# Five matmuls instead of six for each k-step of the single projection tiles, with part of the sum finished outside TensorE

## The diff under test

In 56 tiles (16 q, 12 k, 12 v, the twelve gate tiles gd and gw, four y) the tokens are cut at 264 instead of 260. The 264 columns fill bank 0 by three matmuls as before. For the other 256 columns, high x high and high x low become one matmul of 512 columns, whose moving operand is both halves of `act` and which writes the whole of bank 1; low x high is added to the first half of it. The second half is the low part, which is added afterwards: ScalarE copies it out to SBUF, and VectorE adds the first half to it. For the gates VectorE adds it back into PSUM, and tanh and product then run in two pieces each, one slot and two slots later.

```diff
+CUT = 264
+WIDE = TOK - CUT
+def joined(n):
+    kind, _, c = TILES[n]
+    return len(UNITS_OF_TILES[UNIT_OF[n]]) == 1 and (kind[0] in "qkv" or kind in ("gd", "gw") or (kind == "y" and c == 0))
...
+        if joined(n):
+            put(s + 1, "low", n, 0.45)
+            if kind[0] == "g":
+                put(s + 2, "gate", n, 0.8)
...
-        act_hi = sb("act_hi", [P, KT, TOK], F32R)
-        act_lo = sb("act_lo", [P, KT, TOK], F32R)
+        act = sb("act", [P, 2, KT, TOK], F32R)
+        act_hi, act_lo = act[:, 0, :, :], act[:, 1, :, :]
...
+                    if joined(n):
+                        first, end = kt == 0, kt == KT - 1
+                        both = zb[:, 1, :].rearrange("p (a t) -> p a t", a=2)
+                        nc.tensor.matmul(zb[:, 0, 0:CUT], hi[:, w], act_hi[:, kt, 0:CUT], start=first, stop=False)
+                        nc.tensor.matmul(zb[:, 0, 0:CUT], hi[:, w], act_lo[:, kt, 0:CUT], start=False, stop=False)
+                        nc.tensor.matmul(both, hi[:, w], act[:, :, kt, CUT:TOK], start=first, stop=False)
+                        nc.tensor.matmul(zb[:, 0, 0:CUT], lo[:, w], act_hi[:, kt, 0:CUT], start=False, stop=end)
+                        last = nc.tensor.matmul(both[:, 0, :], lo[:, w], act_hi[:, kt, CUT:TOK], start=False, stop=end)
+                        continue
...
+                def parts(dst):
+                    nc.scalar.activation(dst[:, CUT:TOK], zb[:, 1, WIDE:2 * WIDE], ACT.Copy)
+                    nc.scalar.activation(dst[:, 0:CUT], zb[:, 0, 0:CUT], ACT.Copy).then_inc(s_low, 1)
...
-                    nc.scalar.activation(two(cat_t[:, cat_slot(kind, h, c), :]), zz, ACT.Copy).then_inc(free, 1)
+                    parts(cat_t[:, cat_slot(kind, h, c), :])
...
-                    nc.scalar.activation(two(gate_t[:, gate_slot(kind, h, c), :]), zz, ACT.Tanh, scale=0.5).then_inc(s_tanh, 1)
+                    nc.scalar.activation(gate_t[:, gate_slot(kind, h, c), CUT:TOK], zb[:, 1, WIDE:2 * WIDE], ACT.Copy).then_inc(s_low, 1)
...
+            def gate_tanh(n):
+                act.wait_ge(s_glow, GATES[n] + 1)
+                nc.scalar.activation(slot[:, 0:CUT], zb[:, 0, 0:CUT], ACT.Tanh, scale=0.5)
+                nc.scalar.activation(slot[:, CUT:TOK], zb[:, 1, 0:WIDE], ACT.Tanh, scale=0.5).then_inc(s_tanh, 1)
...
+            def gate_out(n):
+                dve.wait_ge(s_tanh, TANHS[n] + 1)
+                nc.vector.scalar_tensor_tensor(slot[:, 0:CUT], slot[:, 0:CUT], 1.0, zb[:, 0, 0:CUT], ALU.add, ALU.mult)
+                nc.vector.scalar_tensor_tensor(slot[:, CUT:TOK], slot[:, CUT:TOK], 1.0, zb[:, 1, 0:WIDE],
+                                               ALU.add, ALU.mult).then_inc(s_zfree[n % 2], 1)
...
+            def low_add(n):
+                dve.wait_ge(s_low, LOWS[n] + 1)
+                if kind[0] == "g":
+                    low = gate_t[:, gate_slot(kind, h, c), CUT:TOK]
+                    nc.vector.tensor_tensor(z[u % 2][:, 1, 0:WIDE], low, z[u % 2][:, 1, 0:WIDE], ALU.add).then_inc(s_glow, 1)
+                    return
...
+                nc.vector.tensor_tensor(tile, tile, z[u % 2][:, 1, 0:WIDE], ALU.add).then_inc(s_zfree[u % 2], 1)
```

More of the change, by code:

```diff
@@ L322, in plan @@
         if UNIT_OF[n] not in PAIR_AT:
-            put(s + (4, 1)[n] if n < 2 else s, "evac", n, 0.65 if kind in ("gd", "gw") else 1.3 if kind == "gm" else 0.0)
+            put(s + (4, 1)[n] if n < 2 else s, "evac", n, 1.3 if kind == "gm" else 0.0)
+        if joined(n):
+            put(s + 1, "low", n, 0.45)
+            if kind[0] == "g":
+                put(s + 2, "gate", n, 0.8)
         if kind in ("mk", "mv", "kd", "kw", "vd", "vw"):
@@ L412, in plan @@
     for k in range(3):
-        put(max(fin0 + (0, 3, 5)[k], DONE[AT["gw", 3, 0]] + (0, 0, 1)[k]), "fin", k, 0.8)
+        put(max(fin0 + (0, 3, 5)[k], DONE[AT["gw", 3, 0]] + (0, 0, 3)[k]), "fin", k, 0.8)
     assert STEPS[-1][3] + 3 < IN_END - 4 and fin0 + 5 < IN_END - 10
@@ L418, in plan @@
         put(IN_END + T_SPLIT_AT[j], "T", ("split", j))
-    rank = {"ynat": 5.5, "norm": 8, "evac": 0, "part": 0, "sum": 0, "P": 1, "B": 2, "D": 3, "C": 4, "A": 5, "do": 7, "dk": 8, "dv": 8}
+    rank = {"low": 0, "gate": 0, "ynat": 5.5, "norm": 8, "evac": 0, "part": 0, "sum": 0, "P": 1, "B": 2, "D": 3, "C": 4, "A": 5, "do": 7, "dk": 8, "dv": 8}
     used = {"tb": 1, "ob": 0, "sb": 0}
@@ L471 @@
         KEPT[_tile] = len(KEPT) + 1
+GATES = {n: i for i, n in enumerate(n for n, t in enumerate(TILES) if t[0] in ("gd", "gw"))}
+LOWS = {n: i for i, n in enumerate(n for n in range(N_TILES) if joined(n))}
 TANHS = {n: i for i, n in enumerate(n for n, t in enumerate(TILES) if t[0][0] == "g")}
@@ L665, in hybrid_decoder @@
         s_tanh = sem("gate_tanh")
+        s_low = sem("low_part_copied")
+        s_glow = sem("gate_low_part_added")
         s_bias = [sem("bias_loaded0"), sem("bias_loaded1")]
@@ L1378, in evac @@
                         act.wait_ge(s_keep, KEPT["gd", 3, 1] if kind == "kw" else KEPT["gd", h - 1, 1])
-                    nc.scalar.activation(two(kT_t[:, key_slot(kind, h, c), :]), zz, ACT.Copy).then_inc(free, 1)
+                    parts(kT_t[:, key_slot(kind, h, c), :])
                 elif kind[0] == "v":
@@ L1384, in evac @@
                         act.wait_ge(s_keep, KEPT[TILES[prev]])
-                    nc.scalar.activation(two(tall[:, 0, :]), zz, ACT.Copy).then_inc(free, 1)
+                    parts(tall[:, 0, :])
                 elif kind == "gm":
@@ L1407, in evac @@
                     if c == 0:
-                        nc.scalar.activation(two(tall[:, h % 2, :]), zz, ACT.Copy).then_inc(free, 1)
+                        parts(tall[:, h % 2, :])
                     else:
@@ L1411, in evac @@
                         nc.scalar.activation(tall[:, h % 2, a:b], zb[:, c - 1, 0:b - a], ACT.Copy).then_inc(free, 1)
+            def gate_tanh(n):
+                kind, h, c = TILES[n]
+                zb, slot = z[n % 2], gate_t[:, gate_slot(kind, h, c), :]
+                act.wait_ge(s_glow, GATES[n] + 1)
+                nc.scalar.activation(slot[:, 0:CUT], zb[:, 0, 0:CUT], ACT.Tanh, scale=0.5)
+                nc.scalar.activation(slot[:, CUT:TOK], zb[:, 1, 0:WIDE], ACT.Tanh, scale=0.5).then_inc(s_tanh, 1)
             def part_copy(k):
@@ L1523, in slot @@
                         evac(what)
+                    elif kind == "gate":
+                        gate_tanh(what)
                     elif kind == "part" and what[1] == "c1":
@@ L1777, in evac @@
                     nc.vector.tensor_tensor(dst, z[n % 2][:, n // 2 % 2, 0:N_MEM], r_mem[:, :], ALU.mult).then_inc(s_zfree[n % 2], 1)
-                if kind[0] != "g":
+                if kind != "gm":
                     return
-                slot = tall[:, h % 2, :] if kind == "gm" else gate_t[:, gate_slot(kind, h, c), :]
+                slot = tall[:, h % 2, :]
                 dve.wait_ge(s_tanh, TANHS[n] + 1)
@@ L1783, in evac @@
                 nc.vector.scalar_tensor_tensor(two, two, 1.0, z[n % 2][:, :, 0:HALF], ALU.add, ALU.mult).then_inc(s_zfree[n % 2], 1)
[L1784 to L1791, removed]
+                dve.wait_ge(s_zfree[n % 2], n // 2 + 1)
@@ new lines, in evac @@
+                dve.wait_ge(s_ofree, USE["C", LAST_STEP["mem", 3]]["ob"] + 1)
+                _, _, free, last_use = turned_bank((WINDOW, DB - 1))
+                dve.wait_ge(free, last_use + 1)
+                out = cat_t[:, cat_slot(kind, h, c), :]
+                nc.vector.scalar_tensor_tensor(out, out, 0.5, slot, ALU.mult, ALU.mult).then_inc(s_gated, 1)
+            def gate_out(n):
+                kind, h, c = TILES[n]
+                zb, slot = z[n % 2], gate_t[:, gate_slot(kind, h, c), :]
+                dve.wait_ge(s_tanh, TANHS[n] + 1)
+                nc.vector.scalar_tensor_tensor(slot[:, 0:CUT], slot[:, 0:CUT], 1.0, zb[:, 0, 0:CUT], ALU.add, ALU.mult)
+                nc.vector.scalar_tensor_tensor(slot[:, CUT:TOK], slot[:, CUT:TOK], 1.0, zb[:, 1, 0:WIDE],
+                                               ALU.add, ALU.mult).then_inc(s_zfree[n % 2], 1)
@@ new lines, in low_add @@
+            def low_add(n):
+                kind, h, c = TILES[n]
+                u = UNIT_OF[n]
+                dve.wait_ge(s_low, LOWS[n] + 1)
[3 more added lines that the diff above has]
+                    return
+                if kind[0] == "q":
+                    tile = cat_t[:, cat_slot(kind, h, c), CUT:TOK]
+                elif kind[0] == "k":
+                    tile = kT_t[:, key_slot(kind, h, c), CUT:TOK]
+                else:
+                    tile = tall[:, h % 2 if kind == "y" else 0, CUT:TOK]
+                nc.vector.tensor_tensor(tile, tile, z[u % 2][:, 1, 0:WIDE], ALU.add).then_inc(s_zfree[u % 2], 1)
@@ L2098, in slot @@
                         evac(what)
+                    elif kind == "low":
+                        low_add(what)
+                    elif kind == "gate":
+                        gate_out(what)
```

(2 more changed lines are left out.)

## The computation

```python
hp = rms_norm(yp, g_norm[l])
qd, kd, vd, gd, qw, kw, vw, gw, qm, gm = split_projection(hp, w_in[l])   # z = h @ w_in, 2048 x 7168
od = diff_attn_prompt(qd, kd, vd, lam, slopes_diff)
ow = dilated_prompt(qw, kw, vw, slopes_dil)
mk, mv = memory_kv(mem_prompt, g_mem_norm[l], w_mem_kv[l])
om = memory_attn(qm, mk, mv)
yp = yp + gated_merge(od, gd, ow, gw, om, gm, g_subln[l], lam_init, w_out[l], yp.dtype)
# gated_merge: concatenate([od * silu(gd), ow * silu(gw), om * silu(gm)]) @ w_out
# the same for the 8 sample tokens, against paged caches; then a last rms_norm
```

## Baseline

| | before |
|---|---|
| time, median of 3 | 1022.7 us |
| span of the profiled execution | 1024.2 us |
| PE busy | 1001.9 us (98%), 8103 matmuls |
| PEld busy | 982.1 us (96%), 8103 weight loads |
| DVE busy | 724.6 us (71%), 2687 instructions |
| ACT busy | 441.4 us (43%), 1169 instructions |
| chain that ended last | PE 91%, DMA 2%, DVE 2%, ACT 2%, issue 2% |
| lines in that chain | PE z L1101 71%, PE z L1127 8% |

### Profiler output for the unedited kernel

How to read it: one execution, slowest core, us unless ns; L and a number is a source line. 1 busy time by engine, 2 the same in 40 slices (tenths; PEclk the granted TensorE clock), 3 DMA queues, 4 the chain that set the end, 5 groups by cost and what they waited for, 6 DMA issues and landing times.

```text
span 1024.2 us, 24053 instructions
## 1 busy us (share of the span) xinstructions
PE 1001.9 (98%) x8103; PEld 982.1 (96%) x8103; DVE 724.6 (71%) x2687; ACT 441.4 (43%) x1169; POOL 55.6 (5%) x122
## 2 busy tenths in 40 slices
PE   7899999999999999999999999999999999999995
PEld 7899999999999999999999999999999999999995
DVE  5683267677788877778777667577774786588874
ACT  5673222322333333443343544325565365545552
POOL 0100000000000000000000001000000100000002
PEclk9999999999999999999999999999999999999998
DMA  8864289988878877776866686899661524234424
GB/s 271 276 183 120 65 248 268 291 260 249 253 219 265 253 234 230 229 218 206 247 198 182 190 256 191 227 284 279 193 196 55 157 77 150 94 103 145 124 84 167
DMA packets 254522, 203.33 MB, mean 199 GB/s; under 512 B 12481, under 2 KB 207671, under 8 KB 253751
## 3 DMA queue, kind: packets, MB, share of 16 engines
q1 hardware_dynamic: 253934, 200.67, 65.7%
q10 hardware_dynamic: 464, 1.12, 0.3%
HBM read 189.98 MB, written 11.76 MB: 197 GB/s over the span
## 4 chain that ended last, share of the span: by engine, by line
PE 91%; DMA 2%; DVE 2%; ACT 2%; issue 2%; POOL 0%; DVEq 0%; SPq 0%; POOLq 0%; ACTq 0%
PE z L1101 71%; PE z L1127 8%; PE o_ps L1197 2%; PE s_ps L1160 2%; PE t_ps L1147 2%; DMA w_raw<-in_w_mem_kv_dram 2%; PE t_ps L1187 1%; PE s_ps L1165 1%; PE o_ps L1202 1%; DVE w_lo L1685 1%; PE s_ps L1033 1%; PE o_ps L1206 1%; PE o_ps L1246 1%; ACT w_hi L1355 1%; DMA pages<-in_cache_mem_k_dram 1%
## 5 line engine op out<-in xcount | busy, mean ns | idle before, releaser
L1101 PE MATMUL z<-act_hi,w_hi 128*128 128x260 f32 (+1 forms) x2048 | 442.1, 292 | 1.1 <-DVE w_lo L1685 1.1
L1101 PE MATMUL z<-act_hi,w_lo 128*128 128x260 f32 (+1 forms) x2048 | 423.1, 283 | 0.0
L1101 PE MATMUL z<-act_lo,w_hi 128*128 128x260 f32 (+1 forms) x2048 | 422.2, 283 | 0.0
L1101 PEld LDWEIGHTS z<-act_hi,w_hi 128*128 128x128 f32 x2048 | 322.2, 189 | 7.3 <-issue 2.8
L1101 PEld LDWEIGHTS z<-act_lo,w_hi 128*128 128x128 f32 x2048 | 320.7, 189 | 0.0
L1101 PEld LDWEIGHTS z<-act_hi,w_lo 128*128 128x128 f32 x2048 | 320.3, 189 | 0.0
L1685 DVE TENSOR_TENSOR w_lo<-w_raw,w_hi 128x512 fp32r<-128x512 f32 x302 | 207.2, 688 | 134.7 <-ACT w_hi L1355 133.7
L1355 ACT ACTIVATE w_hi<-w_raw 128x512 fp32r<-128x512 f32 x302 | 186.3, 626 | 201.6 <-PE z L1101 173.6
L1874 DVE CUSTOM_DVE_ANT_0 pages<-pages,q_bc 128x128 f32<-128x128 f32 x640 | 144.5, 288 | 23.0 <-DMA pages<-in_cache_k_win_dram 14.1
L1903 DVE SCALAR_TENSOR_TENSOR v_acc<-pages,dec_a,v_acc 128x256 f32<-128x256 f32 x224 | 94.5, 479 | 1.9 <-DMA pages<-in_cache_v_diff_dram 1.8
L1482 ACT ACTIVATE probs<-probs,st_n 128x128 f32<-128x128 f32 (+3 forms) x48 | 26.8, 558 | 80.1 <-DVE st_n L1813 79.6
(11 more groups left out here) (236 smaller groups left out, 1123.3 us busy)
## 6 DMA issues: line engine op xcount, KB each, us to landing
w_raw<-in_w_in_dram SPq DMA_DIRECT2D x224, 256.0 KB, 4.5
pages<-in_cache_k_diff_dram SPq DMA_DIRECT2D x128, 256.0 KB, 4.9
pages<-in_cache_v_diff_dram SPq DMA_DIRECT2D x128, 256.0 KB, 3.8
w_raw<-in_w_out_dram SPq DMA_DIRECT2D x64, 256.0 KB, 2.9
w_raw<-in_w_mem_kv_dram SPq DMA_DIRECT2D x32, 256.0 KB, 6.1
cat<-in_x_prompt_dram SPq DMA_DIRECT2D x8, 1024.0 KB, 7.9
q_bc<-q_rows_dram SPq DMA_DIRECT2D x32, 256.0 KB, 6.6
pages<-in_cache_mem_k_dram SPq DMA_DIRECT2D x16, 256.0 KB, 6.5
```

What stands on the lines that cost most here:

```text
L1101: last = nc.tensor.matmul(zb[:, bank, 0:b - a], lhs[:, w], rhs[:, kt, a:b], start=(kt == 0 and m == 0), stop=(kt == KT - 1 and m == 2))
```

## Expected

The prediction took TensorE (PE 98% busy) to bound the kernel: 1022.7 - 8.2 (one matmul less a k-step) + 1 (late transposes and scores) = 1015.5 us, range 1010.5 to 1020.5.

## On the chip

Slower: a run takes 1.1% more time than it did.

The changed kernel took 1034.7 us (median of 5, 1030.8 to 1037.1) against 1022.7 us before: ratio 1.0111, interval 1.0093 to 1.0128. It is 12.0 us slower; 7.2 us faster was forecast.

The account below looks back on a forecast made before the run.

Parts of the forecast that it names:

- one matmul less in each of 896 k-steps: In 56 tiles of 16 k-steps, 708.5 ns a k-step against 717.6: 9.1 ns x 896 = 8.2 us off the path.
- the allowance of 1 us for "a few come late": Transposes and scores one slot later wait for DVE instead of ACT; a few late where DVE is 90% busy: 1 us.
- The rival that the prediction named for the slower side: DVE falls behind weight splits and additions, PE waits some 0.25 us at 56 tiles, 14 us: 1028 us; slower side 0.10.
- 224.6 was assumed: The joined matmul of 512 columns: 213.3 ns for columns plus 11.3 ns for the instruction, 224.6 ns.
- as assumed (121.3): Each of three matmuls of 264 columns: 110 ns for columns plus 11.3 ns for the instruction, 121.3 ns.
- the cost beside the columns: At one column a cycle, each matmul carries 11.3 ns for the instruction; one of 256 columns carries 13.3 ns.
- TensorE bounds the kernel: Whole kernel: PE is 98% busy, the chain that ended last is 91% PE, granted clock 1.00.
- the buffers `z` had slack enough: DVE additions and second ACT copy are mostly off the path: z buffers alternate, with a tile of about 11 us to be freed.

## Afterwards

### Why the prediction was wrong

The forecast was 1015.5 us, 7.2 us faster: 8.2 us gained by one matmul less in each of 896 k-steps, 1 us given back to waits for VectorE. The kernel took 1034.7 us against 1022.7, 12.0 us slower.

- **The main cause.** VectorE's new addition stands one slot (a quarter of a tile) behind ScalarE's copy in the plan, and VectorE runs through its plan in order, nearly a slot behind TensorE. So in the tile looked at the addition came 5.8 us after a copy that was done, and the transposes of k and v tiles, which stand on TensorE's path in the same slot, waited for it: eleven waits, 8.0 us, about 10 us with refilling. In the kernel before they needed only ScalarE's copy, done a slot earlier. With the addition and the gates' last steps placed one slot earlier and nothing else changed the kernel took 1022.3 us instead of 1034.7, and the waits were gone: 12.4 us hang on the place of VectorE's addition. Two kernels that differ in that place alone, both with the planner's costs of before, are 12.4 us apart in their profiles, and 10.8 us of that come in at these transposes.
- **The step that failed** is the allowance of 1 us for "a few come late". It was argued from the load: VectorE had 26.91 of 30 us busy and would get 0.41 us more a tile. The load was nearly harmless: with the joined matmuls and a spare VectorE instruction of 0.41 us in each of the 56 tiles the kernel took 0.9 us more than with the joined matmuls alone, within the noise. What counts for an engine that works in order is what is queued ahead of the instruction when its input is ready. In the tile looked at that was an attention step, for whose scores VectorE itself stood 2.0 us, a weight split, and eight units of 0.21 us. This was to be read in the plan: copy in slot s, addition and transpose both in slot s + 1, and TensorE's scores for the attention step only at the end of slot s. The rival that the prediction named for the slower side, VectorE falling behind its work and TensorE waiting 0.25 us at each of 56 tiles, had the right waiter and came nearest, at 1028 us. But it too argued from the load; the wait came as 0.7 us on average at eleven tiles that had a transpose behind them, 14 us forecast for it and about 10 us found.
- **The gain was put at more than twice its size.** Forecast were 9.1 ns a k-step, 8.2 us; a tile of 16 k-steps became 0.07 us shorter, 4.4 ns a k-step. With the join alone, and the low part left out, the kernel took 1019.7 us, 3.5 us less than before. The matmul of 512 columns takes 231 to 233 ns to the next start where 224.6 was assumed, which is most of the difference; those of 264 take 121 to 122 ns, as assumed (121.3). So taking the cost beside the columns as fixed was nearly right for 256 to 264 columns and not for 512. Even with no wait at all the kernel would have come out near 1019 us and not at 1015.5.
- **Smaller terms.** The change also told the planner, which spreads the sample attention over the slots, of more VectorE work in 56 tiles; that moved sample attention, which the forecast did not think of; the kernels with these new costs took 1.5 to 2 us more, with intervals that overlap. Step by step from the kernel before, by medians: -3.5 (join) + 1.0 (addition in a good place; -2.5 in all) + 1.5 (new costs; -1.0) + 13.0 (one slot late) = +12.0 us. Of these steps the first and the last are clear of noise, the two between are not.
- **What was right:** TensorE bounds the kernel; a matmul less is worth something though no column is saved; the buffers `z` had slack enough, no profile shows a wait for their release of more than 0.2 us.

The best complete version, with the addition in ScalarE's slot and the planner's costs of before, takes 1021.0 us, ratio 0.9979 (0.9970 to 0.9988) to before.

### What to carry to other kernels

When a change puts a second engine between a result and its reader, look up in the order of that engine what is queued ahead of the new instruction, not how busy the engine is; put it right behind the instruction that feeds it, and before the bulk work that nobody waits for. Look there too for items that wait themselves: an idle engine is no sign that it would have been free for the new instruction. Moving the reader later is no equal remedy: it may land on a bank or buffer that another reader holds in that slot, as here, where it cost some 7 us more, in part by TensorE's clock. Size a gain per instruction over a whole tile, boundaries included, and take the price of a new shape from a shape as large.

### What the runs showed of the hardware that was not expected

TensorE's granted clock fell to half for 3.4 us behind some of the waits of 2 us and more. Stretches (length, busy PE, PEld, DVE, ACT, POOL, clock, DMA) of the changed kernel, in and behind the wait of the first memory step:

```profile
569.00:571.60 2.60, 0.18 (x2) 0.00 (x0) 1.27 (x11) 2.13 (x11) 0.25 (x1) 1.00 0.26 63
571.70:575.70 4.00, 4.00 (x17) 3.44 (x18) 2.34 (x11) 1.61 (x5) 0.00 (x0) 0.57 0.73 222
```

of the kernel with the transposes one slot later, behind its two waits of 2.81 us:

```profile
288.10:291.60 3.50, 3.50 (x15) 3.27 (x16) 3.08 (x22) 0.31 (x1) 0.00 (x0) 0.54 0.04 5
466.00:469.50 3.50, 3.50 (x17) 3.26 (x18) 3.08 (x10) 0.31 (x1) 0.00 (x0) 0.60 0.02 8
```

of the kernel with the early addition and the gates as before, behind a wait of 2.0 us at the memory step:

```profile
565.80:568.00 2.20, 2.20 (x9) 1.82 (x8) 0.99 (x3) 0.41 (x1) 0.00 (x0) 0.50 0.90 286
```

and of the kernel with the addition one slot earlier in all 56 tiles, behind a wait of 2.4 us at the same step:

```profile
566.00:569.00 3.00, 3.00 (x23) 2.85 (x22) 1.93 (x12) 1.84 (x11) 0.00 (x0) 1.00 0.77 254
```

0.57 over 4 us is 1.2 GHz for 3.4 of them, so the wait of 2.5 us cost 1.7 us more after it had ended. After the 2.4 us wait the clock stayed at 2.4 GHz, and in the changed kernel after the eleven waits of up to 1.0 us too. The length of the wait alone does not decide it in these runs: 2.0 us was followed by the drop and 2.4 us was not. A wait of this length can cost 1.7 us more than itself in one execution and only itself in another, and that makes part of the spread between runs of one kernel: with the addition one slot earlier the runs at a mean granted clock of 0.996 and 0.997 took 1020.6 to 1023.1 us, those at 0.993 to 0.995 1022.5 to 1025.1.

The matmul of 512 columns took 231 ns to the next start, against 2 x 120 ns for two of 256: one instruction less was worth some 9 ns of the 240, where the forecast had 15. The Trainium skill, page "TensorE: Matmul & The Clock Gate", section "Back-to-back issue gap", gives for 512 columns about 216 ns apart by its formula and about 131 ns sustained; the trace agrees with neither, and the nearer is the formula.
